# A streaming encoder layer on eight cores: SyncE's order of loads and stores in the projection stage, the split of a core's own tokens, one exponential and the index products moved

## The chip, the cores and the metric

The kernel runs on 8 cores of one Trainium2 chip. All cores run the same program on their own data; they don't exchange anything. The metric is the device time of the slowest core in microseconds. Lower is better.

## The reference

One layer of an encoder. x of the prompt is 2048 tokens by 1024; a sample of 32 new tokens continues a cache of 512.

```python
h = rms_norm(x, attn_norm)
q_lat, kv_lat, kr, qb, kb, vb, iq, ik, iw = split(h @ w_in)      # 384,256,32,512,128,128,512,64,8 columns
qa = rms_norm(q_lat) @ w_q_b                                     # 8 heads of 64 + 32 rotary
c_kv, k_rope = rms_norm(kv_lat), rope(kr)
qB, kB, iq, ik = partial_rope(qb), partial_rope(kb), partial_rope(iq), partial_rope(ik)
kv = concat(cache, c_kv) @ w_kv_b
o_a = softmax(chunk-causal(q_nope k_nope + q_rope k_rope)) v     # group A, dense
score = sum_h iw[h] * relu(iq[h] . ik)                           # group B: indexer
o_b = attention over the top 256 (sample: 136) keys by score
x = x + concat(o_a, o_b) @ w_o
x = x + (silu(h2 @ w_gate) * (h2 @ w_up)) @ w_down               # h2 = rms_norm(x)
return rms_norm(x), and the new c_kv, k_rope, kB, vB, ik
```

All products of the projection are made in three terms, from a high and a low part of each operand (`split_products`, L50 to L54), so every operand needs ScalarE for its high part and VectorE or GpSimd for its low part.

## The kernel before

The program is `project`, then `attend_prompt`, `mix_out` and `ffn`, one behind the other. Only `project` is touched, and in it also `sample_attention`, whose pieces it interleaves.

`project` computes the keys of all tokens on each core, and the queries of the core's own 260 tokens (two blocks of 128 and 4 of the sample). It goes through `N` = 17 items: 16 prompt tiles and, third, the sample's 32 tokens. An item i has a transposed copy (`xt`, two buffers, for the products) and a plain copy (`x`, one buffer, for the mean square). For each item

- SyncE loads both: `load_xt(i)` waits until `cut` and the low part of item i-2 are done, `load_x(i)` until `power(i-1)` has squared the one buffer;
- ScalarE: `cut` makes the high part of `xt` (L828), `power` the sum of squares of x (L836), `take_z` takes the 608 columns of z in two chunks (L861), `rstd` and `z_rstd` the roots. In iteration i it does `take_z(i)`, then the fills of the item, then `cut(i+2)` and `power(i+2)`;
- TensorE: `z_products(i)`, 48 products of 304 columns in two chunks c = 0, 1, then the fills, then `turn_key(i-2)`. The products of item i wait until chunk c of item i-1 is taken;
- VectorE: means, `z_rows`; GpSimd: the low part of `xt` (L798) and `rotate_keys(i-2)`; SyncE: `store_rows(i-2)`, five stores, once the rows are rotated.

The fills (`FILLS`, items 2 to 6) are the queries: twelve weight tiles I0 to I3, L0 to L2, W, B0 to B3 (`WTILES`, 24 products each with the own tokens), lower-case i0 to b3 the turned copy of a tile, X and R norms, A0 to A7 the heads of group A. A weight tile is loaded into one of three buffers (`load_wq(w)` waits until the low part of weight w-3 is made), `high(w)` and `low_weight(w)` split it two weights ahead. The own tokens are loaded once (`own`) and split by `split_own`. A turned tile is added on GpSimd into one of two `z_out` and stored by `store_q`; `store_qa` stores the heads of group A and `q_stored` waits for all these stores.

From item 7 on the pieces j = 0 to 19 of the sample's attention follow, one per half item: j = 0 and 1 need the index queries and weights back from memory (`sample_loads(1)`), j = 2 adds the weighted `rel` over the heads (L225), j = 3 needs `qa` (`sample_loads(2)`), j = 4 makes the scores of group A and VectorE their minimum, the exponential `exps(0)` (L304) follows and j = 5 transposes the probabilities (L206). VectorE searches the sample's threshold bit by bit in pieces 3 to 13. `index_units(i, c)` spreads 16 index products of the first prompt block, each with a relu and an addition, over items 11 and 12, and from item 13 on VectorE does twelve search steps of that block.

Each engine runs its own instructions in the order written; there is one DMA queue, SyncE's.

Of the kernel before, what the change touches and what calls it, by code (L numbers as in the profile page):

```python
# [27 lines left out]
HI, DI = 8, 64  # L28
# [89 lines left out]
def sample_attention(nc, io, scr, m, ident, w_k, mine, p_s, p_x):  # L118
# [172 lines left out]
    def scalar(act):  # L291
        def take(n, to, src):
            act.wait_ge(s_turn, n)
            act.activation(to, src, ACT.Copy).then_inc(s_take, 1)

        def take_probs(n, x):
            w = BL[-1][1]
            act.wait_ge(s_turn, n)
            act.activation(probt[x][:, 0:4, :], p_x[:, 0:4 * R], ACT.Copy).then_inc(s_take, 1)
            act.activation(probt[x][0:w, 4, :], p_x[0:w, 4 * R:5 * R], ACT.Copy).then_inc(s_take, 1)  # L300

        def exps(x):
            act.wait_ge(s_min, x + 1)
            act.activation(prob[x][:, :], prob[x][:, :], ACT.Exp, bias=negm[:, x:x + 1], scale=-1.0, accum_out=rsum[:, x:x + 1]).then_inc(s_exp, 1)  # L304

        def sample_piece(j):
            if j == 0:
                take(1, ikr_t[:, :], p_x[0:DI + ROPE, 0:W])
            if j == 1:
                take(2, lat_t[:, 0, :], p_x[:, 0:W])  # L310
            if j == 2:
                act.wait_ge(s_fold, 1)
                act.activation(score[:, :], p_s[0:R, 0:W], ACT.Copy).then_inc(s_score, 1)
                take(3, lat_t[:, 1, :], p_x[:, 0:W])
            if j == 3:
                act.wait_ge(s_ql, 1)
                act.activation(q_lat[:, :, :], p_s[:, 0:2 * R], ACT.Copy).then_inc(s_qlt, 1)
                take(4, kb_t[:, :], p_x[:, 0:W])
            if j == 5:
                exps(0)  # L320
                take_probs(5, 0)
            if j == 7:
                take(6, mixed_t[:, :, :], p_x[:, 0:2 * R])
            if j == 8:
                act.wait_ge(s_oa, 1)
                a_out = p_s[:, 0:HA * MINE].rearrange("p (k x t) -> p k x t", x=2, t=MINE)
                for x in range(2):
                    rows = slice(x * VA, (x + 1) * VA)
                    act.activation(mine[rows, 0:HA // 2, :], a_out[rows, :, x, :], ACT.Copy).then_inc(s_oat, 1)
            if j == 16:  # L330
                exps(1)
            if j == 17:
                take_probs(7, 1)
            if j == 19:
                act.wait_ge(s_turn, 8)
                b_out = p_x[:, 0:R].rearrange("p (k x t) -> p k x t", x=2, t=MINE)
                for g in range(G):
                    for x in range(2):
                        act.activation(mine[x * DH:(x + 1) * DH, HA // 2 + 2 * g:HA // 2 + 2 * g + 2, :],
                                       b_out[g * DH:(g + 1) * DH, 2 * g:2 * g + 2, x, :], ACT.Copy).then_inc(s_take, 1)  # L340

        return sample_piece
# [80 lines left out]
N = len(ITEMS)  # L423
# [5 lines left out]
INDEX_FROM = 11  # L429
# [6 lines left out]
WTILES = ["I0", "I1", "I2", "I3", "L0", "L1", "L2", "W", "B0", "B1", "B2", "B3"]  # L436
WCOLS = [HI if w == "W" else P for w in WTILES]
WOFF = [KD * sum(WCOLS[:n]) for n in range(len(WTILES) + 1)]
AHEAD_W = 2
# [14 lines left out]
def share(items, slot, slots):  # L454

    if not 0 <= slot < slots:
        return []
    return items[len(items) * slot // slots:len(items) * (slot + 1) // slots]
# [17 lines left out]
def project(nc, io, scr, pre):  # L476


    with ExitStack() as ctx:
# [81 lines left out]

        def index_units(i, c):

            return share(list(range(HI * UNITS)), 2 * (i - INDEX_FROM) + c, 4)

        def searched(i):

# [31 lines left out]
        def filled(eng, f):  # L599
            eng.wait_ge(s_fill, fill_no[f] + 1)  # L600
# [8 lines left out]
        def _(sp):  # L609
# [7 lines left out]
            def load_x(i):  # L617
                if i:
                    sp.wait_ge(s_sq, i)
                sp.dma_start(x[:, :], io["x"][i, :, :]).then_inc(s_x, 16)  # L620

            def load_w(k):
                if k >= S:
                    sp.wait_ge(s_wlo, k - S + 1)
                sp.dma_start(stage[k % S], io["w_keys"][k, :, :]).then_inc(s_w[k % S], 16)
# [66 lines left out]
            load_w(2)  # L692
            load_xt(1)
            for k in range(3, KD):
                load_w(k)
            load_x(0)
            load_xt(2)
            sp.dma_start(own[:, :, :], io["x_own_t"]).then_inc(in_own, 16)
            for src, dst in ((io["g_kv"], g_kv[:, :]), (io["rope16"], rope16[:, :, :, :]), (io["rope32"], rope32[:, :, :, :]),
                             (io["ident"], ident[:, :])):  # L700
                sp.dma_start(dst, src).then_inc(s_const, 16)
            load_x(1)
            load_wq(0)
            for src, dst in ((io["perm"], perm[:, :]), (io["turn16"], turn16[:, :, :]), (io["turn32"], turn32[:, :]),
                             (io["g_q"], g_q[:, :])):
                sp.dma_start(dst, src).then_inc(in_qconst, 16)
            load_wq(1)
            load_x(2)
            load_wq(2)
            for i in range(N):  # L710
                if i + 3 < N:
                    load_xt(i + 3)
                if i > 1:
                    store_rows(i - 2)
                if i == 6:
                    filled(sp, "B3")
                    sample_loads(sp, 0)
                if i == 3:
                    sp.dma_start(wqb[:, :, :, :], io["w_q_b"]).then_inc(in_wqb, 16)
                for f in FILLS.get(i, []):  # L720
                    if f in WTILES and WTILES.index(f) + 3 < len(WTILES):
                        load_wq(WTILES.index(f) + 3)
                    if f == "R":
                        store_iw()
                    if f.upper() in TURNED and f != f.upper():
                        store_q(f.upper())
                if i + 3 < N:
                    load_x(i + 3)
                if i == 6:
                    store_qa()  # L730
                    q_stored()
                    sample_loads(sp, 1)
                if i == 7:
                    sample_loads(sp, 2)
                if i == 8:
                    sample_loads(sp, 3)
                    block_query(q_lo, "iq", 0, in_q)
                    sp.dma_start(iw[:, :], scr["iw"][:, 0:P].rearrange("h t -> t h"), allow_slow_non_contiguous=True).then_inc(in_iw, 16)
                    sp.dma_start(bias, io["bias"][0, :, :]).then_inc(in_bias, 16)
                    sp.dma_start(at["iw"][:, :], scr["iw"][:, P:2 * P].rearrange("h t -> t h"), allow_slow_non_contiguous=True).then_inc(s_biw, 16)  # L740
                if 0 <= i - BOOT_FROM < 3:
                    load_attend(i - BOOT_FROM)
# [77 lines left out]
        def _(act):  # L820
# [101 lines left out]
            for k in range(KD):  # L922
                if k == 3:
                    cut(1)
                act.wait_ge(s_w[k % S], 16 * (k // S + 1))
                act.activation(wk_hi[:, k, :], stage[k % S], ACT.Copy, scale=g_attn[:, k:k + 1]).then_inc(s_whi, 1)
            power(0)
            rstd(0)
            for i in range(N):
                take_z(i)  # L930
                if i == 0:
                    cut(2)
                    power(1)
                else:
                    z_rstd(i - 1)
# [3 lines left out]
                    power(2)  # L939
                if i + 1 < N:  # L940
                    rstd(i + 1)
                if i == 1:
                    split_own()
                for f in FILLS.get(i, []):
                    take_fill(f)
                if 1 <= i < N - 2:
# [154 lines left out]
        def _(dve):  # L1101
# [134 lines left out]
            for i in range(N):  # L1236
                for c in range(2):
                    for q in index_units(i, c):
                        index_add(q)
                    if c == 0:  # L1240
                        for j in pieces(i, c):
                            sample_piece(j)
                z_means(i)
                if i == 0:
                    mean(1)
                    dve.wait_ge(s_const, 16 * 4)
                else:
                    z_rows(i - 1)
                if i == N - 1:
                    z_rows(i)  # L1250
                if i == 1:
                    mean(2)
                    split_own()
                    for w in range(AHEAD_W):
                        low_weight(w)
                for f in FILLS.get(i, []):
                    take_fill(f)
                if 1 <= i < N - 2:
                    mean(i + 2)
                if keys_taken(i) is not None:  # L1260
                    split_keys(keys_taken(i))
                for j in pieces(i, 1):
                    sample_piece(j)
                for n in searched(i):
                    steps[n][1]()
# [1132 lines left out]
```

## Time and profile before

| | before |
|---|---|
| median of 2 runs | 839.61 us (838.96 to 840.26) |
| profiled execution | 842.9 us, span of its slowest core 841.0 us |
| spans of the eight cores | 831.2 to 841.0 us |
| granted clock of the eight cores | 0.928 to 0.947 |
| busy in the span | PE 732.7 us (87%), DVE 496.8 (59%), ACT 393.0 (47%), POOL 274.8 (33%) |

PE is TensorE's products, DVE VectorE, ACT ScalarE, POOL GpSimd, SP SyncE. The page's own times are of one execution on the slowest core; the difference of 842.9 and 841.0 us lies around the span. The granted clock is the share of 2.4 GHz that TensorE was given.

### The profile page before, as it was taken

The numbers are of one execution on the slowest core, as the hardware profiler recorded it, in microseconds if no ns is written. First come the engines' busy times: TensorE is split into PE (matmuls) and PEld (weight loads), VectorE is DVE, ScalarE is ACT, GpSimd is POOL, SyncE is SP. The second block draws the span as 40 slices with busy tenths as digits, with TensorE's granted clock in tenths as the row PEclk, the third lists the DMA queues.
The fourth block names the chain that finished last, engine by engine and source line by source line (L and its number), as shares of the span: only waits on it lengthen the run. The fifth ranks groups of instructions, "written<-read, shape, count | busy, mean of one in ns | idle before, by whom it ended". The sixth has DMA issues, their size and how long they took to land. (4 is left out here: it accounts for less than half of the span.)

```text
span 841.0 us, 12886 instructions; the slowest of 8 cores (831.2 to 841.0 us)
## 1 busy us (share of the span) xinstructions
PE 732.7 (87%) x4843; PEld 657.5 (78%) x4843; DVE 496.8 (59%) x916; ACT 393.0 (47%) x668; POOL 274.8 (33%) x327
## 2 busy tenths in 40 slices
PE   5796899877896586798899999999798999999994
PEld 5796799656786454576667779899798999999994
DVE  4342434244788699966869998533244666667332
ACT  5651344434444453664635446566245343444542
POOL 0142246333246332400110000770023656555650
PEclk9898799787996789999979999999799999999998
DMA  8745535572244270005000005000527666555641
GB/s 264 257 128 190 170 98 170 133 198 74 77 129 142 64 175 26 1 1 101 11 9 2 1 1 200 1 2 1 146 56 197 180 165 186 159 162 167 187 130 52
DMA packets 113526, 92.76 MB, mean 110 GB/s; under 512 B 18188, under 2 KB 102996, under 8 KB 112728
## 3 DMA queue, kind: packets, MB, share of 16 engines
q1 hardware_dynamic: 113464, 91.93, 38.9%
q8 instruction: 39, 0.64, 0.3%
q14 instruction: 23, 0.19, 0.1%
HBM read 81.82 MB, written 8.00 MB: 107 GB/s over the span
## 5 line engine op out<-in xcount | busy, mean ns | idle before, releaser
L1896 POOL TENSOR_TENSOR fw_w_lo<-fh_stage,fw_w_hi 128x1024 fp32r<-128x1024 f32 (+1 forms) x38 | 111.0, 2921 | 109.6 <-ACT fw_w_hi L1889 109.6
L52 PE MATMUL pj_zp<-pj_wk_hi,pj_xt_hi 128*128 128x304 f32 x256 | 87.2, 340 | 16.7 <-DVE pj_wk_lo L1232 10.0
L52 PE MATMUL ff_bank<-fh_h_hi,fw_w_hi 128*128 128x260 f32 x352 | 100.0, 284 | 0.9 <-PEq L77 0.8
L54 PE MATMUL ff_bank<-fh_h_hi,fw_w_lo 128*128 128x260 f32 x352 | 100.0, 284 | 0.0
L53 PE MATMUL ff_bank<-fh_h_lo,fw_w_hi 128*128 128x260 f32 x352 | 99.9, 284 | 0.0
L1628 ACT ACTIVATE pre_probt<-at_p_t 128x512 f32<-128x512 f32 x96 | 52.3, 595 | 77.7 <-PE at_p_t L1515 77.5
L53 PE MATMUL pj_zp<-pj_wk_lo,pj_xt_hi 128*128 128x304 f32 x256 | 84.3, 329 | 0.0
L54 PE MATMUL pj_zp<-pj_wk_hi,pj_xt_lo 128*128 128x304 f32 x256 | 83.5, 326 | 0.0
L798 POOL TENSOR_TENSOR pj_xt_lo<-pj_xt,pj_xt_hi 128x1024 fp32r<-128x1024 f32 x15 | 35.9, 2396 | 128.3 <-ACT pj_xt_hi L828 102.2
L1889 ACT ACTIVATE fw_w_hi<-fh_stage 128x2048 fp32r<-128x2048 f32 (+1 forms) x38 | 64.0, 1685 | 28.0 <-PE ff_bank L54 20.6
L1896 DVE TENSOR_TENSOR fw_w_lo<-fh_stage,fw_w_hi 128x1024 fp32r<-128x1024 f32 (+1 forms) x38 | 45.4, 1197 | 49.2 <-ACT fw_w_hi L1889 49.2
L93 DVE TENSOR_SCALAR_CACHE_REDUCE at_rel<-at_score,pre_bits 128x2048 bf16<-128x2048 f32 x31 | 72.6, 2343 | 0.2
L52 PEld LDWEIGHTS pj_zp<-pj_wk_hi,pj_xt_hi 128*128 128x128 f32 x256 | 55.0, 215 | 19.5 <-issue 17.8
L52 PEld LDWEIGHTS ff_bank<-fh_h_hi,fw_w_hi 128*128 128x128 f32 x352 | 66.8, 190 | 1.5 <-issue 1.2
L54 PEld LDWEIGHTS ff_bank<-fh_h_hi,fw_w_lo 128*128 128x128 f32 x352 | 66.9, 190 | 0.0
L53 PEld LDWEIGHTS ff_bank<-fh_h_lo,fw_w_hi 128*128 128x128 f32 x352 | 66.8, 190 | 0.0
L1620 ACT ACTIVATE at_prob<-at_prob,at_st 128x1024 f32<-128x1024 f32 x48 | 53.3, 1145 | 13.6 <-DVE at_st L1771 13.6
L1530 PEld LDWEIGHTS at_p_o<-at_VA,pre_probt 128*128 128x128 f32 x384 | 49.7, 204 | 9.6 <-issue 8.4
L53 PEld LDWEIGHTS pj_zp<-pj_wk_lo,pj_xt_hi 128*128 128x128 f32 x256 | 55.1, 215 | 0.8
L54 PEld LDWEIGHTS pj_zp<-pj_wk_hi,pj_xt_lo 128*128 128x128 f32 x256 | 54.7, 214 | 0.0
L1515 PE MATMUL at_p_t<-pre_ident,at_prob 128*128 128x128 f32 x384 | 51.9, 280 | 2.4 <-ACT at_prob L1620 2.4
L52 PE MATMUL ff_bank<-fw_a_hi,fw_w_hi 128*128 128x260 f32 x176 | 50.6, 287 | 0.8 <-DVE fw_w_lo L1896 0.3
(345 smaller groups left out, 1865.6 us busy)
## 6 DMA issues: line engine op xcount, KB each, us to landing
fh_stage<-in_w_gate SPq DMA_DIRECT2D x22, 512.0 KB, 4.1
fh_stage<-in_w_up SPq DMA_DIRECT2D x22, 512.0 KB, 5.3
fh_stage<-in_w_down SPq DMA_DIRECT2D x16, 704.0 KB, 5.3
pj_xt<-in_xT SPq DMA_DIRECT2D x17, 512.0 KB, 5.1
pj_x<-in_x SPq DMA_DIRECT2D x17, 512.0 KB, 4.2
pq_w<-in_w_q SPq DMA_DIRECT2D x11, 512.0 KB, 5.7
wo_raw<-in_w_o SPq DMA_DIRECT2D x8, 512.0 KB, 9.2
out_p_latent<-pj_zk SPq DMA_DIRECT2D x16, 128.0 KB, 1.8
```

The lines of the kernel that those rows point to most:

```text
L52: pe.matmul(out, lhs[0], rhs[0], start=start, stop=False)
L53: pe.matmul(out, lhs[0], rhs[1], start=False, stop=False)
L54: return pe.matmul(out, lhs[1], rhs[0], start=False, stop=stop)
L93: step(dve.tensor_scalar(hit, score, thr, 0.0, ALU.is_ge, ALU.add, cnt))
L798: pool.tensor_tensor(xt_lo[n % 2][:, :, :], xt[n % 2][:, :, :], xt_hi[n % 2][:, :, :].bitcast(F32), ALU.subtract).then_inc(s_lo_pool, 1)
L1515: mm = pe.transpose(p_t[t_turn.at(n, f) % 2][:, b * P:(b + 1) * P], prob[h % 2][:, a + b * P:a + (b + 1) * P], ident[:, :])
L1530: mm = pe.matmul(to, probt[t_turn.at(n, f) % 2][:, b, :], vals, start=blk == 0, stop=blk == t.W // P - 1)
L1620: act.activation(to, to, ACT.Exp, bias=negm[:, n * H + h:n * H + h + 1], scale=-1.0).then_inc(t_exp.sem, 1)
L1628: act.activation(probt[a][:, :, :], p_t[a][:, :], ACT.Copy).then_inc(t_pt.sem, 1)
L1889: act.activation(self.w_hi[u % DEPTH][:, 0:w], self.stage[u % DEPTH][:, 0:w], ACT.Copy).then_inc(self.s_whi, 1)
L1896: eng.tensor_tensor(self.w_lo[a][:, at], self.stage[a][:, at], self.w_hi[a][:, at].bitcast(F32), ALU.subtract).then_inc(self.s_wlo[half], 1)
```

## The change

SyncE's order in `project` is rewritten. x(0) is loaded ahead of the last two key weights; x and xt are loaded one item later relative to the stores (x one item ahead, xt two, where both were three ahead); a query weight's load stands where its buffer comes free (five weights ahead in the list, where it was three), a turned tile's store one fill later. The sample's first two groups of loads go out at item 6 before the heads of group A are stored; that store, the wait for it and the third group follow at item 7, behind the stores of item 5. ScalarE and VectorE split the own tokens in iteration 0, ahead of `power(1)` and `mean(1)`, where it was iteration 1; `power(0)` stands ahead of the last key weight. `exps(0)` moves from piece 5 to piece 4, and the index products start at the second chunk of item 11 and end in the first of item 13.

```diff
-            if j == 5:
+            if j == 4:
                 exps(0)
+            if j == 5:
                 take_probs(5, 0)
@@ index_units
-            return share(list(range(HI * UNITS)), 2 * (i - INDEX_FROM) + c, 4)
+            return share(list(range(HI * UNITS)), 2 * (i - INDEX_FROM) + c - 1, 4)
@@ SyncE
             for k in range(3, KD):
+                if k == 6:
+                    load_x(0)
                 load_w(k)
-            load_x(0)
             load_xt(2)
             sp.dma_start(own[:, :, :], io["x_own_t"]).then_inc(in_own, 16)
...
+            load_wq(0)
             load_x(1)
-            load_wq(0)
...
             load_wq(1)
-            load_x(2)
             load_wq(2)
-            for i in range(N):
-                if i + 3 < N:
-                    load_xt(i + 3)
+            store_later = [None]
+
+            def flush():
+                if store_later[0]:
+                    store_q(store_later[0])
+                store_later[0] = None
+
+            for i in range(1, N):
+                if i + 1 < N:
+                    load_x(i + 1)
+                if i + 2 < N and i > 0:
+                    load_xt(i + 2)
+                if i == 1:
+                    load_wq(3)
+                    load_wq(4)
                 if i > 1:
                     store_rows(i - 2)
-                if i == 6:
-                    filled(sp, "B3")
-                    sample_loads(sp, 0)
                 if i == 3:
                     sp.dma_start(wqb[:, :, :, :], io["w_q_b"]).then_inc(in_wqb, 16)
                 for f in FILLS.get(i, []):
-                    if f in WTILES and WTILES.index(f) + 3 < len(WTILES):
-                        load_wq(WTILES.index(f) + 3)
+                    if f in WTILES and WTILES.index(f) + 5 < len(WTILES):
+                        load_wq(WTILES.index(f) + 5)
                     if f == "R":
                         store_iw()
+                    if f not in WTILES or f[0] in "LW":
+                        flush()
                     if f.upper() in TURNED and f != f.upper():
-                        store_q(f.upper())
-                if i + 3 < N:
-                    load_x(i + 3)
+                        store_later[0] = f.upper()
                 if i == 6:
+                    flush()
+                    for a in range(2):
+                        sp.wait_ge(s_qst[a], 16 * 2)
+                    sp.wait_ge(s_wst, 32)
+                    sample_loads(sp, 0)
+                    sample_loads(sp, 1)
+                if i == 7:
                     store_qa()
                     q_stored()
-                    sample_loads(sp, 1)
-                if i == 7:
                     sample_loads(sp, 2)
@@ ScalarE
                 if k == 3:
                     cut(1)
+                if k == 7:
+                    power(0)
...
-            power(0)
             rstd(0)
...
                 if i == 0:
                     cut(2)
+                    split_own()
                     power(1)
...
-                if i == 1:
-                    split_own()
@@ VectorE
                 if i == 0:
+                    split_own()
+                    for w in range(AHEAD_W):
+                        low_weight(w)
                     mean(1)
...
                 if i == 1:
                     mean(2)
-                    split_own()
-                    for w in range(AHEAD_W):
-                        low_weight(w)
```

## Rows read from the trace of the kernel before

**Rows 1.** The page's first line

```profile
span 841.0 us, 12886 instructions; the slowest of 8 cores (831.2 to 841.0 us)
```

**Rows 2.** Timeline of VectorE, then its busy time (count), clock, DMA in a window

```profile
205.20 0.69 DVE L1138 TENSOR_TENSOR pre_KI<-pj_kbank,pre_KI 64x512 fp32r<-64x512 f32 x1
...
289.06 0.69 DVE L1138 TENSOR_TENSOR pre_KI<-pj_kbank,pre_KI 64x512 fp32r<-64x512 f32 x1
...
205.20:289.80 84.60, 68.67 (x190) 0.84 0.38 111
```

**Rows 3.** Waits of TensorE from 0 to 320: total us, times, longest

```profile
PE pj_pb L52 <- DVE pq_w_lo L1162: 14.5, 3, 7.8
...
PE pj_pb L206 <- ACT pj_sample_prob L304: 8.6, 2, 5.4
...
PE pj_ibank L1030 <- DVE pre_KI L1138: 4.7, 1, 4.7
PE pj_pb L217 <- DMA pj_sample_qi<-scr_iq: 3.7, 1, 3.7
```

**Rows 4.** Timeline of TensorE: start, us, instruction, [idle before, releaser]

```profile
29.19 0.38 PE L52 MATMUL pj_zp<-pj_wk_hi,pj_xt_hi 128*128 128x304 f32 x1 [2.83 <-ACT pj_zk L861]
...
40.30 0.56 PE L52 MATMUL pj_pb<-pq_y_hi,pq_w_hi 128*128 128x260 f32 x1 [2.65 <-DVE pq_w_lo L1162]
...
47.95 0.47 PE L52 MATMUL pj_pb<-pq_y_hi,pq_w_hi 128*128 128x260 f32 x1
...
51.01 0.60 PE L1072 MATMUL pj_pb<-pq_z_q,pq_perm 128*128 128x260 f32 x2
...
82.61 0.56 PE L52 MATMUL pj_pb<-pq_y_hi,pq_w_hi 128*128 128x260 f32 x1 [7.77 <-DVE pq_w_lo L1162]
...
99.59 0.56 PE L52 MATMUL pj_pb<-pq_y_hi,pq_w_hi 128*128 128x260 f32 x1 [4.07 <-DVE pq_w_lo L1162]
...
104.89 0.30 PE L52 MATMUL pj_zp<-pj_wk_hi,pj_xt_hi 128*128 128x304 f32 x1
...
139.32 0.38 PE L52 MATMUL pj_zp<-pj_wk_hi,pj_xt_hi 128*128 128x304 f32 x1
...
158.53 1.10 PE L225 MATMUL pj_pb<-pj_sample_rel,pj_sample_fold 32*32 32x512 f32 x4
```

**Rows 5.** Timeline of ScalarE

```profile
24.10 1.04 ACT L828 ACTIVATE pj_xt_hi<-pj_xt 128x1024 fp32r<-128x1024 f32 x1
...
34.62 3.32 ACT L884 ACTIVATE pq_y_hi<-pq_own,pj_g_attn 128x260 fp32r<-128x260 f32 x8
...
41.57 1.04 ACT L828 ACTIVATE pj_xt_hi<-pj_xt 128x1024 fp32r<-128x1024 f32 x1
...
80.15 1.06 ACT L894 ACTIVATE pq_w_hi<-pq_w 128x1024 fp32r<-128x1024 f32 x1 [15.12 <-DMA pq_w<-in_w_q]
```

**Rows 6.** Timeline of SyncE's issues: start, us of the issue

```profile
72.51 0.70 SPq L633 DMA_DIRECT2D pq_w<-in_w_q  x1
...
141.88 0.35 SPq L620 DMA_DIRECT2D pj_x<-in_x  x1
142.33 0.38 SPq L658 DMA_DIRECT2D scr_qa<-pq_own  x1
...
150.20 0.37 SPq L642 DMA_DIRECT2D out_p_latent<-pj_zk  x1
...
152.13 0.47 SPq L642 DMA_DIRECT2D out_p_ik<-pj_zk  x1
```

**Rows 7.** Part 5 of the page: GpSimd's low part of xt, busy, mean ns

```profile
L798 POOL TENSOR_TENSOR pj_xt_lo<-pj_xt,pj_xt_hi 128x1024 fp32r<-128x1024 f32 x15 | 35.9, 2396 | 128.3 <-ACT pj_xt_hi L828 102.2
```

**Rows 8.** Landing of the x loads, then DMA issues of 0 to 320: KB, us

```profile
DMA to landing us min/median/max: 3.1/4.2/10.7
...
scr_qa<-pq_own SPq DMA_DIRECT2D x1, 780.0 KB, 5.7
```

**Rows 9.** Groups by line, VectorE, 200 to 240: one addition of an index product

```profile
L1150 DVE SCALAR_TENSOR_TENSOR pre_score<-pj_rel,pj_iws,pre_score 128x512 f32<-128x512 f32 x14 | 10.3, 750 | 4.2 <-ACT pj_rel L859 3.9
```

More of the change, by code:

```diff
@@ L318, in sample_piece @@
                 take(4, kb_t[:, :], p_x[:, 0:W])
+            if j == 4:
+                exps(0)
             if j == 5:
-                exps(0)
                 take_probs(5, 0)
```

## The prediction

> **What bounds the kernel now.** I read first the header of the page, then the waits of TensorE in the stage that the change edits, then the timelines around them. The span is 841.0 us [rows 1] and all that the diff touches lies in `project`. VectorE's last step there starts at 289.06 [rows 2]; the attention behind it cannot start before `project` ends, and nothing behind is edited, so the change is worth what it moves 289.06. The waits of TensorE up to 320 us list what can be won: 14.5 us for the low part of the query weights, 8.6 for sample probabilities, 4.7 for the split keys, 3.7 for the sample's index queries [rows 3]. The timeline of TensorE says where: the brackets at 29.19 (2.83), 40.30 (2.65), 82.61 (7.77) and 99.59 (4.07) [rows 4].
>
> The biggest is no transfer limit. ScalarE waits 15.12 us until 80.15 for a query weight [rows 5] whose issue is at 72.51 [rows 6]: SyncE was held in its own queue, by row loads three items ahead and by stores of turned queries. From about 205 on another engine matters. VectorE splits the second group of keys at 205.20 and the last at 289.06; in the 84.6 us from there to 289.8 it is busy 68.67 [rows 2], in short dependent steps whose hand-over gaps are not counted, so it is nearer to full than 81%. A gain ahead of 205 arrives at the end only as far as VectorE's work starts earlier.
>
> **Part 1, the start (`split_own` ahead of `power(1)`).** ScalarE's block from `own` to the second weight split runs from 34.62 to 41.57, 7.0 us. It now starts behind `cut(2)`, 24.10+1.04 = 25.1 [rows 5], and ends near 32.3, as the second weight has to land. Then come `power(1)`, about 1.2, and VectorE's low part and mean, together to 34.3; the first chunk of item 1 is taken by 35. TensorE's products of item 2 wait for this take: they started at 29.19 [rows 4] and now start at about 35.2: **+6.0**. In return fill I0 finds its weights, -2.65, and runs warm: cold, fill B0 took 104.89-99.59 = 5.3 us, warm a fill takes 51.01-47.95 = 3.06 [rows 4]; I0 was cold for a part, so between 0 and 2.2, I take 1.3. Net +2.1. That x(0) is loaded ahead of two key weights and squared before the last split is put at nothing: the cover is the products of items 0 and 1, which run to 29.19-2.83 = 26.36 [rows 4]. Without that cover it would cost the 1.2 of `power`.
>
> **Part 2, weights five ahead.** Loads 3 and 4 go out at about 35, load 5 as soon as its buffer is split, near 49 instead of 72.51 [rows 6]. The waits at L1 (7.77) and B0 (4.07) go [rows 4], and with them two cold fills, 2 x 2.2. New: x is loaded only one item ahead, so `power(5)` waits for its row load, and the low part of weight W comes 0.6 late. Sum -7.8-4.1-4.5+0.6 = **-15.8**; in all -13.7 when item 5's products start (104.89 becomes 91.2), and so still at item 7, where 139.32 [rows 4] becomes about 125.7. The stores one fill later are put at nothing: each still lands before its `z_out` is written again, two turned tiles on; the cover is at least one fill, 3.06, and if it went, 1 to 2 us for a store's landing.
> A fill ran at 1.2 GHz behind a stall of 4.07, and in 3.06, at 2.4, without one. The Trainium skill (TensorE: Matmul & The Clock Gate, "HAM oscillation — how this bites in real kernels") says that a wait for a transfer that is long enough brings the lower clock back and is paid each time. By it the two removed waits give 4.5 more and the new one below takes 2 again; the sum without either would be 2.5 us smaller, 832.
>
> **Part 3, sample loads.** The index queries are fetched at item 6, ahead of `qa`'s store; their wait of 3.7 goes [rows 3], less 1.1 because x(8), issued behind eleven sample loads, holds ScalarE ahead of the take of the first transposed keys. With 0.6 for a warm start -3.2, together -16.9: the fold product of 158.53 [rows 4] could run at 141.6.
> It will not, and to this step I gave most weight. SyncE's new order is x(8), xT(9), the stores of item 5, `store_qa`, `q_stored`, the w_k and qa loads, and only then x(9), which before went out at 141.88, ahead of the qa store at 142.33 [rows 6]. Worked out: the query heads end at 125.7; a low part of 2.4 [rows 7] behind the next cut and GpSimd's rotation of like length bring the rows of item 5 to about 132; five stores take 152.13+0.47-150.20 = 2.4 [rows 6], 134.5; the qa store lands 5.7 later [rows 8], 140.6 with its issue; three loads, 142.5. x(9) lands at 147 to 148 (median 4.2 [rows 8], behind three loads). ScalarE wants it near 138. Behind that instruction stand, on ScalarE, the take of the transposed latents and, through `mean(9)` on VectorE, the weighting of `rel`, for which the fold product waits. So TensorE resumes at about 150.5: **+8.9**, and cold, +1.9. Left: -6.1. From below the wait costs 4 (stores of item 5 out at once), from above 15 (a landing of 10.7 [rows 8]); I take the middle, which the median supports.
> The Trainium skill (DMA: Bandwidth & Descriptors, "Anatomy of one DMA") puts a DMA at 2.0 us plus bytes over 436e3 per us; by that estimate the 780 KB of the qa store land in 3.8 us, the wait is 1.9 shorter and the end 828. The row has 5.7 [rows 8], and it is used.
>
> **Part 4, `exps(0)` one piece earlier.** The exponential no longer stands behind ScalarE's cut and power of item 9. The stall of 5.4, the longer of two that make 8.6 [rows 3], goes, and the next 24 products are warm, -2.5 (2.2 for 260 columns, by 304/260), but the transposed probabilities are taken behind ScalarE's iteration, +1.2: **-6.7**, in all -12.8.
>
> **Part 5, index products half a slot later.** The wait of 4.7 for the keys [rows 3] is covered by the first chunk of item 11. But x(12), again only one item ahead, is about 2 us late, so the keys are split at 194.2, 11.0 earlier than 205.20 [rows 2], not 12.8. From there VectorE's 84.6 us count. They hold the same steps; of the sixteen additions of 0.75 [rows 9] four move from item 11 to item 13, where nothing is idle. From below that costs nothing, as no step is added; from above 4 x 0.75 and a late x(15), 2. I take +1, nearer to nothing since VectorE has 16 us that are not busy: **-10.0** at 289.06.
>
> **Sum:** +2.1-15.8-3.2+8.9+1.9-6.7 = -12.8 at TensorE; +1.8 on the way to VectorE; +1.0 there: -10.0. The profiled execution took 842.9 for its span of 841.0; the median of the runs is 839.6. So 832.9 profiled and **830** as a median.
>
> **Rivals.**
> 1. *The tail follows TensorE, and x(9) costs only the lower 4.* For it: VectorE's 16 us that are not busy [rows 2]. Against: its steps wait on each other. The end then moves by 12.8+5 = 18: 822. Chance 0.2.
> 2. *Row loads one ahead are late in every slot of the tail.* For it: stores and loads share SyncE. Against: a slot is longer than a landing of 4.2 [rows 8]. With 1 us in each of seven slots the gain falls to 3: 837. Chance 0.15.
> 3. *Slower.* The same mechanism as the one that decides: from a landing of about 8 us on, `power(i+2)` is late by the excess in each of ten slots, passed on in full; at 10.7, the longest row load [rows 8], that is 27 against the 10 gained: 857. Against: the median. Chance 0.05.
> That the weights still come late is excluded: nothing but the buffer holds them in the new order.
>
> The forecast has 0.6. Faster by over 2% (below 822.8) needs rival 1 whole, 0.16; 2% is about what a measurement of this kernel can tell from no change; slower by over 2% has 0.03. The range of 819 to 837 takes in rivals 1 and 2 and leaves out the third.
>
> **What would show it.** Right: no wait for `pq_w_lo` above 1 us; item 2's products from about 35; ScalarE waiting for x up to 147 and TensorE 7 to 11 us at the fold product; no wait for `sample_prob` the first time; keys split near 194; VectorE's last split near 279. Wrong: the fold product without a wait (then 822), ScalarE waiting for x in every slot (then 837 and more), or VectorE idle after 200 by many us.

## The result, and the profile after

The changed kernel takes 0.9952 of the time of the kernel before (95% interval 0.9936 to 0.9968): 838.4 us against 842.0 in the median of some 30 runs each, about 4 us less. The forecast was 0.9886, 830 us. It started from 839.6 for the kernel before, which these runs put at 842.0: of the 8.4 us between 830 and 838.4, some 2.4 are that start and some 6 the change. Profiled it took 836.0 us with a span of 834.2, against 842.9 and 841.0 [rows 1]. The medians take in every execution and the ratio only undisturbed ones, and where two cores of one die ran at a lower granted clock inside a compared stretch, the mean of the other six is given beside that of all eight.

The waits of TensorE and ScalarE on core 0 (the slowest) up to 320 us: engine, line and tile that waited, what it waited for, us in total, times, longest.

```profile
PE pj_pb L225 <- DVE pj_sample_rel L380: 11.0, 1, 11.0
PE pj_pb L206 <- ACT pj_sample_prob L304: 9.8, 1, 9.8
PE pj_zp L52 <- ACT pj_zk L876: 9.6, 1, 9.6
PE pj_ibank L1045 <- ACT pj_rel L874: 7.1, 5, 3.6
PE pj_pb L52 <- DVE pq_w_lo L1177: 4.5, 2, 2.9
...
ACT pj_x L851 <- DMA pj_x<-in_x: 50.9, 11, 12.0
```

Against [rows 3]: the wait for the weights' low parts fell from 14.5 to 4.5 us, those for the keys and for the index queries are gone. But ScalarE now waits 50.9 us, 11 times, for rows of x; in the kernel before this same line read 5.0 us in 3 waits:

```profile
ACT pj_x L836 <- DMA pj_x<-in_x: 5.0, 3, 2.8
```

The wait for the sample's probabilities has changed its place. The first one, 5.36 us in the kernel before, is gone; the 9.8 us are those of the second exponential, for which the kernel before waited 3.28:

```profile
264.73 0.69 PE L206 MATMUL pj_pb<-pre_ident,pj_sample_prob 32*128 32x32 f32 x5 [9.79 <-ACT pj_sample_prob L304]
```

Where the rows are awaited, ScalarE's timeline of core 0 tells (start, duration, instruction, bracket with the idle time before it):

```profile
46.79 1.06 ACT L851 ACTIVATE pj_x<-pj_x 128x1024 f32<-128x1024 f32 x1 [4.81 <-DMA pj_x<-in_x]
65.34 1.06 ACT L851 ACTIVATE pj_x<-pj_x 128x1024 f32<-128x1024 f32 x1 [8.00 <-DMA pj_x<-in_x]
84.97 1.06 ACT L851 ACTIVATE pj_x<-pj_x 128x1024 f32<-128x1024 f32 x1 [8.37 <-DMA pj_x<-in_x]
...
137.22 1.06 ACT L851 ACTIVATE pj_x<-pj_x 128x1024 f32<-128x1024 f32 x1 [3.02 <-DMA pj_x<-in_x]
154.67 1.06 ACT L851 ACTIVATE pj_x<-pj_x 128x1024 f32<-128x1024 f32 x1 [12.01 <-DMA pj_x<-in_x]
...
258.34 1.06 ACT L851 ACTIVATE pj_x<-pj_x 128x1024 f32<-128x1024 f32 x1 [5.72 <-DMA pj_x<-in_x]
```

These are power(3), (4), (5), (8), (9) and (16); power(2), (7), (12), (14) and (15) wait 1.3 to 2.3 us each. SyncE's issues say why the loads came late:

```profile
52.05 5.99 SPq L634 DMA_DIRECT2D pq_w<-in_w_q  x2
58.08 0.43 SPq L621 DMA_DIRECT2D pj_x<-in_x  x1
...
142.08 0.37 SPq L659 DMA_DIRECT2D scr_qa<-pq_own  x1
146.67 1.17 SPq L184 DMA_DIRECT2D lt_rows<-in_w_kT  x2
147.88 0.64 SPq L185 DMA_DIRECT2D pj_sample_qa<-scr_qa  x1
148.56 0.64 SPq L621 DMA_DIRECT2D pj_x<-in_x  x1
```

x(4) stands behind two weight loads of which the second waits for its buffer, x(9) behind the landing of the `qa` store. TensorE's and VectorE's milestones of the same core, to be held against [rows 2, 4]:

```profile
36.10 0.59 PE L52 MATMUL pj_zp<-pj_wk_hi,pj_xt_hi 128*128 128x304 f32 x1 [9.56 <-ACT pj_zk L876]
...
98.28 0.30 PE L52 MATMUL pj_zp<-pj_wk_hi,pj_xt_hi 128*128 128x304 f32 x1
...
132.71 0.38 PE L52 MATMUL pj_zp<-pj_wk_hi,pj_xt_hi 128*128 128x304 f32 x1
...
157.09 1.03 PE L225 MATMUL pj_pb<-pj_sample_rel,pj_sample_fold 32*32 32x512 f32 x1 [11.04 <-DVE pj_sample_rel L380]
```

```profile
200.11 0.69 DVE L1153 TENSOR_TENSOR pre_KI<-pj_kbank,pre_KI 64x512 fp32r<-64x512 f32 x1
...
287.91 0.68 DVE L1153 TENSOR_TENSOR pre_KI<-pj_kbank,pre_KI 64x512 fp32r<-64x512 f32 x1
```

Item 5's products start 6.6 us earlier (98.28 for 104.89), item 7's again 6.6 (132.71 for 139.32), the fold product 1.4, the split of the keys 5.1, and VectorE's last split 1.2 (287.91 for 289.06). On this core the gain is made by item 5 and between the fold product and the keys, where the first exponential was moved, and it is given back between item 7 and the fold product, where x(9) is late, and in VectorE's stretch behind the keys, which is 87.8 us long instead of 83.9.

### The profile page after: what moved, and what is told of

Same layout as the page of the kernel before. It is cut to its first block and busy times, and to the rows that moved or that the text cites. A ratio compares the mean times of both kernels' runs of the same rounds, so it can differ in the third digit from the quotient of the medians.

```text
span 834.2 us, 12886 instructions; the slowest of 8 cores (826.0 to 834.2 us)
## 1 busy us (share of the span) xinstructions
PE 721.8 (87%) x4843; PEld 646.3 (77%) x4843; DVE 497.7 (60%) x916; ACT 392.2 (47%) x668; POOL 270.1 (32%) x327
## 5 line engine op out<-in xcount | busy, mean ns | idle before, releaser
L1545 PEld LDWEIGHTS at_p_o<-at_VA,pre_probt 128*128 128x128 f32 x384 | 47.9, 198 | 8.7 <-issue 7.9
```

The costliest lines, as they stand in the source:

```text
L1545: mm = pe.matmul(to, probt[t_turn.at(n, f) % 2][:, b, :], vals, start=blk == 0, stop=blk == t.W // P - 1)
```

## The experiments

One core scatters by 4 us from execution to execution, so the measure is the mean over the eight cores of four readings of the profiled execution: the start of the fold product (L225, the weighted `rel` added over the heads), of the second group's key split and of the attention's first product, and the time from that product to the end ("behind"). In the changed kernel, for instance, the attention starts at 290.0, 284.0, 287.6, 289.7, 283.1, 287.0, 280.6 and 285.4: mean 285.9. Within one kernel the cores lie up to 10 us apart, and e8 and e9, the same kernel twice, differ by 1.1 in this mean, so a difference of 2 between two such means is near what they can tell. Both kernels and all twelve runs, and the ratio of their time to that of the kernel before with its interval:

```
                                        fold   keys  attention  behind   ratio (95%)
before                                 159.5  205.6  291.5      544.4    1
changed                                154.8  197.4  285.9      544.0    0.9952 (0.9936 to 0.9968)
e1 rows before sample loads            146.5  187.1  272.1      543.1    0.9795 (0.9753 to 0.9837)
e2 rows before weights                 142.2  183.6  269.3      543.8    0.9749 (0.9698 to 0.9800)
e3 start undone                        159.7  201.4  290.4      544.6    0.9982 (0.9944 to 1.0020)
e4 index shift undone                  154.2  197.4  293.0      543.9    1.0034 (0.9977 to 1.0091)
e5 x(9) alone                          145.7  193.3  283.2      544.4    0.9924 (0.9854 to 0.9993)
e6 before, exponentials early          160.8  199.1  284.4      543.7    0.9878 (0.9659 to 1.0096)
e7 weights three ahead                 158.1  200.6  290.0      551.9    0.9955 (0.9893 to 1.0016)
e8 rows at item start                  138.4  179.5  263.9      558.1    0.9717 (0.9618 to 0.9817)
e9 the same again                      139.1  180.3  265.0      544.0    0.9696 (0.9657 to 0.9735)
e10 e9, index shift undone             138.7  181.2  267.3      542.8    0.9685 (0.9642 to 0.9728)
e11 e9, start undone                   140.5  182.1  267.1      546.2    0.9699 (0.9666 to 0.9732)
e12 e9, weights three ahead            150.3  192.0  276.7      544.1    0.9792 (0.9756 to 0.9828)
```

**e1, row loads ahead of the sample's loads.**

```diff
-                if i + 1 < N:
-                    load_x(i + 1)
+                if i == 1:
+                    load_x(2)
...
+                if i + 2 < N:
+                    load_x(i + 2)
                 if i == 6:
                     flush()
```

> The changed kernel with one move: each row load x(i+2) is issued at the end of the fills of item i, so from item 7 on ahead of the qa store, of the sample's loads, of the index queries and of the loads for the attention (up to item 6 its place is unchanged but for the sample loads). Theory A (late row loads give the gain back): x(9) goes out near 138 instead of 148.56, ScalarE's wait of 12.0 for it falls below 4, the fold product moves from 157.09 to about 149, the keys are split near 195 instead of 200.1, and attention starts 4 to 6 us earlier: 833 us where the changed kernel has 838. Theory B (VectorE's dependent steps after 200 set the end by themselves, 87.8 us with whatever comes before them): the fold product moves as in A, but attention starts within 1 us of 290.0, and the time stays at 838. Theory C (the sample's own loads, now behind the row load's wait for power(8), become late in its place): the fold product does not move by more than 3.

Measured: x(9) issued at 138.35 on core 0, the fold product 8.3 us earlier, the keys 10.3, the attention 13.8, the time 2.05% under the kernel before. Theory A in direction, and more than it said: the attention moves further than the fold product, so there is more than x(9) in it. B and C are out.

**e2, row loads ahead of the weights too.** As e1, with `load_x(i + 2)` ahead of the loop over the fills.

> The changed kernel with each row load x(i+2) issued ahead of the fills of item i, so neither behind a weight load that waits for its buffer nor behind the sample's loads. Theory A: ScalarE's waits of 8.0 at power(4) and 8.4 at power(5) go, item 5's products start near 91 to 93 instead of 98.28, the fold product near 143 to 146, and the time falls to 830 to 833. Rival (the weights need the queue first: the row load's wait for power(i+1) holds the weight loads behind it): TensorE's waits for the low part of the query weights go back up from 4.5 us to over 10, item 5's products stay at 97 to 99, and only what the first experiment wins is left, about 833 to 835.

Measured: the waits at power(4) and (5) shrink from 8.0 and 8.4 to nothing and 1.4; the wait for the weights' low parts, 4.5 in the changed kernel, is no longer among core 0's waits, so the rival is out. The fold product is at 142.2, a little below A's 143 to 146, attention 2.8 earlier than in e1, and the time 0.9749, lower than A said.

**e3, the start undone.**

```diff
                 if i == 0:
                     cut(2)
-                    split_own()
                     power(1)
...
+                if i == 1:
+                    split_own()
```

(and the same on VectorE; `power(0)` back behind the last key weight; the order of loads stays)

> The changed kernel with its start undone: own tokens split in item 1 as before, power(0) behind the last key weight; order of loads, weights five ahead and all else as changed. Theory A (the start costs what it shows, 6.9 us at item 2's products against 2.65 of I0's wait and some warmth): item 2's products start at 29 to 30, I0 waits again 2 to 3 us, item 5's products are 2 to 3 us earlier than 98.28, and the time is 1 to 3 us below the changed kernel. Rival (the start only moves the same work of ScalarE and VectorE, and what comes later is set by the weights' low parts and row loads): item 5's products stay within 1 us and the time within 0.1%.

Measured: attention 4.5 us later, the fold product 4.9. Both theories miss: the early split is a gain at the attention. In time it is not clear of noise (0.9982 against 0.9952, with overlapping intervals).

**e4, the index shift undone.**

```diff
-            return share(list(range(HI * UNITS)), 2 * (i - INDEX_FROM) + c - 1, 4)
+            return share(list(range(HI * UNITS)), 2 * (i - INDEX_FROM) + c, 4)
```

> The changed kernel with its sixteen index products back in items 11 and 12. Theory A (the shift costs at VectorE: waits of TensorE and ScalarE for adds in item 13 and 87.8 instead of 83.9 us from the keys to the end): the wait for split keys comes back at TensorE with about 4 us at item 11, the keys are split within 1 us of 200.1, ScalarE's waits for the adds fall from 7.1 to about 3, and attention starts 0 to 3 us earlier; time 835 to 838. Rival (the shift is worth the wait that it covers): attention starts 2 to 4 us later, 840 to 842.

Measured: the wait for the keys is back (7.0 us on the slowest core, core 1, and 4.7 to 5.0 on the other seven), the keys are split at the same time and the attention starts 7.1 later. The rival, and more.

**e5, x(9) alone moved ahead of the `qa` store.**

```diff
-                if i + 1 < N:
+                if i + 1 < N and i != 8:
                     load_x(i + 1)
...
                 if i == 7:
+                    load_x(9)
                     store_qa()
```

> The changed kernel with a single load moved: x(9) goes out ahead of the qa store, all other row loads stay. All eight cores' mean start of the attention is the measure: changed kernel 285.9 us, first experiment (all row loads ahead of the sample's, the queries' and the attention's loads) 272.1. Theory A (the one wait of 12.0 us at power(9) carries it): the fold product moves by 8, as there, and the attention starts at 276 to 279; time 826 to 830. Rival (the row loads behind the index queries and the attention's loads, items 10 and 14 to 16, carry at least half): the fold product moves by 8 but the attention starts at 279 or later; time 831 or more.

This run decides what e1 left open. The fold product moves by 9.2, as much as in e1, yet the attention only by 2.7 of e1's 13.8. Cores 6 and 7 had a granted clock of 0.73 and 0.72 from 200 to 285 us, the others 0.82 to 0.84; on those six the attention moves by 4.9 of e1's 14.1. The rival, by either count. ScalarE's timeline of core 0:

```profile
143.34 1.06 ACT L852 ACTIVATE pj_x<-pj_x 128x1024 f32<-128x1024 f32 x1 [3.49 <-DMA pj_x<-in_x]
144.30 0.19 ACT L852 ACTIVATION_READ_ACCUMULATOR pj_x<-pj_x 128x1 f32 x1
165.65 1.06 ACT L852 ACTIVATE pj_x<-pj_x 128x1024 f32<-128x1024 f32 x1 [9.49 <-DMA pj_x<-in_x]
```

power(9) waits 3.49 instead of 12.01, and power(10), which had not waited, 9.49: x(10) goes out at 158.71, behind the loads of the index queries and the bias. The 12 us were the symptom of a place in the queue, and the next load stands in such a place too.

**e6, the kernel before with the exponentials one piece earlier.**

```diff
-            if j == 5:
+            if j == 4:
                 exps(0)
+            if j == 5:
                 take_probs(5, 0)
```

> The kernel before with one edit of the change: the first exponentials of the sample one piece earlier. Theory A (the prediction's -6.7 at TensorE, carried on in full): the first wait for the probabilities (5.4 of 8.6 us) goes, the keys are split at 199 to 200 in the mean of the cores where the kernel before has 205.5, and the attention starts at 285 to 286 instead of 291.5. Rival (the wait only moves to the transposed probabilities' take or to the row sums): keys at 203 or later and attention within 2 of 291.5.

Measured: keys 6.4 earlier and attention 7.1, theory A. But cores 6 and 7 had a lower granted clock than the other six in the stretch where this is decided; first core 5, then core 6 (stretch, its length, busy time and instructions of TensorE's products, its weight loads, VectorE, ScalarE and GpSimd, granted clock, DMA share, GB/s):

```profile
100.00:160.00 60.00, 52.61 (x321) 48.54 (x322) 23.66 (x56) 24.36 (x51) 28.11 (x64) 0.90 0.50 145
```

```profile
100.00:160.00 60.00, 53.08 (x304) 49.90 (x304) 21.61 (x47) 23.81 (x50) 24.26 (x52) 0.79 0.43 127
```

Without them the keys are split 8.9 and the attention starts 9.7 earlier (196.7 and 281.7, against 205.6 and 291.4 on the same cores of the kernel before). Either way this one edit of three lines moves the attention more than the whole change does (5.6). Its time was too unsteady to tell (interval 0.966 to 1.010).

**e7, weights three ahead, rows as changed.**

```diff
-                if i == 1:
-                    load_wq(3)
-                    load_wq(4)
...
-                    if f in WTILES and WTILES.index(f) + 5 < len(WTILES):
-                        load_wq(WTILES.index(f) + 5)
+                    if f in WTILES and WTILES.index(f) + 3 < len(WTILES):
+                        load_wq(WTILES.index(f) + 3)
```

> The changed kernel with query weights loaded three ahead as before, instead of five, and row loads one ahead as changed. Theory A (part 2's sum: the stalls at L1 and B0 and two cold fills, 15.8 us): TensorE's wait for the low part of the query weights is over 10 us again, the fold product and the attention's mean start are 6 to 14 us later than the changed kernel's 154.8 and 285.9, time 845 to 852. Rival (the row loads one ahead had already freed the queue and five ahead only lets a weight's buffer wait stand in front of a row load): within 3 us of 285.9, time 836 to 841.

Measured: attention 4.1 later on all cores. Cores 2 and 3 had a granted clock of 0.81 up to 160 us, the others 0.91 to 0.93; on those six it starts 2.8 later, at 287.8, which is the rival's. TensorE's wait for the low parts is 3.8 us on core 0, not over 10, and ScalarE's waits for rows fall from 50.9 to 37.0. So with late rows, five ahead is worth 3 to 4 us at the attention, not 15.8, and nothing that the time shows (0.9955 against 0.9952). Its 551.9 us behind the attention belong to a granted clock of 0.91 to 0.93 there on cores 4 to 7.

**e8 and e9, row loads at the head of the item.** x(i+2) at the head of item i is the place of the kernel before, which had x(i+3) at the end of item i:

```diff
-                if i + 1 < N:
-                    load_x(i + 1)
+                if i == 1:
+                    load_x(2)
+                elif i + 2 < N:
+                    load_x(i + 2)
...
+                if i == 1:
+                    load_x(3)
                 for f in FILLS.get(i, []):
```

> The second experiment's kernel (row load x(i+2) ahead of the fills of item i) with each row load, from item 2 on, moved further up, to the head of the item, ahead of the stores of an earlier item's rows: the kernel before's place. Theory A (the sooner the better): ScalarE's waits for rows fall from 23.9 to under 12 us, attention starts 1 to 4 us earlier than 269.3 in the mean of the cores; time 815 to 819. Rival (the wait for power(i+1) now holds the stores of rows and the weight loads behind it, as in the kernel before): TensorE's waits for the weights' low parts or ScalarE's for a free row buffer grow, attention starts at 269 to 276, 820 to 826.

> The changed kernel with the row loads in the kernel before's place (x(i+2) at the head of item i, x(2) and x(3) at item 1 as they must be), once more, as the base of the three kernels beside it and for its time. Attention's mean start over the cores was 264.3. Theory A (that start is what this kernel does, and behind it 543 to 545 us follow as in the others): attention at 263 to 266, 812 to 816 us, 3% under the kernel before. Rival (its time of 825 is its own, because the attention runs slower behind it): over 820 again.

Measured: attention at 263.9 and 265.0 (the 264.3 in the expectation had some cores' first product read a few us late). By the start of the attention that is theory A in both. The median times, 825.3 and 819.5 us, lie above its ranges; the kernel before, run beside them, had medians of 850.7 and 844.9. In the profiled execution of e8 the attention and what follows took 558 us, and the granted clock of the whole execution was 0.92 on all cores; in e9 it is 544 at 0.95 to 0.96, and the ratios of the two agree. This is the version that beats both kernels: **3.0% under the kernel before**, about 816 us by the ratio. e9 on core 0, waits and milestones:

```profile
ACT pj_x L855 <- DMA pj_x<-in_x: 7.2, 2, 3.6
```

```profile
91.11 0.30 PE L52 MATMUL pj_zp<-pj_wk_hi,pj_xt_hi 128*128 128x304 f32 x1
...
125.54 0.38 PE L52 MATMUL pj_zp<-pj_wk_hi,pj_xt_hi 128*128 128x304 f32 x1
...
138.65 0.61 PE L225 MATMUL pj_pb<-pj_sample_rel,pj_sample_fold 32*32 32x512 f32 x1
```

```profile
179.53 0.68 DVE L1157 TENSOR_TENSOR pre_KI<-pj_kbank,pre_KI 64x512 fp32r<-64x512 f32 x1
```

Rows are awaited 7.2 us instead of 50.9, both times in the first items, and the fold product stands behind no wait.

**e10, e11, e12: e9 less one part each**, with the edits of e4, e3 and e7.

> The kernel with the row loads in the old place, and the index products back in items 11 and 12. Undoing the shift cost 7.1 us of the attention's mean start with late rows. Theory A (the shift covers the wait for the split keys, 7.0 us there, whatever the rows do): attention 5 to 9 us later than the base. Rival (VectorE's chain is what the late rows stretched; with rows on time the shift is worth no more than the 3.9 of the prediction, 4.9 of wait less 1): 0 to 4 later.

> The kernel with the row loads in the old place, and the start as in the kernel before (own tokens split in item 1). With late rows, undoing the start cost 4.5 us. Theory A (the start is a gain: the splits of own tokens and of the first two weights are off the way before the fills begin): attention 3 to 6 us later than the base. Rival (the prediction's +2.1: it delays item 2's products by 6 and gives back 4; its gain of before came through the rows, which stood behind its weights): attention 0 to 3 us earlier.

> The kernel with the row loads in the old place and the weights three ahead: so loads as in the kernel before, with the other edits of the change. With late rows, three instead of five cost about 4 us. Theory A (part 2's sum of 15.8 at TensorE holds once the rows do not take it back): TensorE's wait for the weights' low part is over 10 us again, attention 10 to 16 us later than the base. Rival (the value stays at the 4 seen with late rows, so part 2 was oversized): 2 to 6 later.

Measured against e9's 265.0: +2.3 without the shift (the rival; the wait for the keys is 3.2 us on core 0), +2.0 without the start (neither theory, nearer to A), +11.7 with weights three ahead (A). In e12 the waits for weights return (core 0; the first two rows are TensorE, the last ScalarE):

```profile
PE pj_pb L52 <- ACT pq_w_hi L910: 4.5, 1, 4.5
PE pj_pb L52 <- DVE pq_w_lo L1178: 3.6, 1, 3.6
...
ACT pq_w_hi L910 <- DMA pq_w<-in_w_q: 19.2, 5, 10.8
```

In time, e10 and e11 can't be told from e9; e12 is about 1% slower.

**The account.** With rows on time: weights 11.7, start 2.0, shift 2.3, the last two no larger than what such a difference can tell; the exponentials, taken alone on the kernel before, 7.1, or 9.7 on six cores. That makes 23.1 to 25.7 of the 26.5 by which e9's attention starts ahead of the kernel before's (291.5 less 265.0). The rest is within the scatter of these differences, so of the loads of the sample, the later stores and x(0), which no run took alone, nothing can be said. The place of the row loads takes 20.9 back (285.9 less 265.0): this is one edit, between the changed kernel and e9, and 2.6% in time. 5.6 remain, and that is the result.

## Why the prediction missed

- **Part 1, +2.1: wrong sign.** The piece that was worked out held (item 2's products at 36.10, forecast 35.2). But undoing the start costs 4.5 us with late rows and 2.0, at the edge of what the measure can tell, with rows on time. In e11 item 2's products start at 32.18, 4 us ahead of the changed kernel, and the attention still starts later than in e9. The wait at I0 (2.68 there) is part of it; where the rest lies was not pinned down.
- **Part 2, -15.8: too large**, 11.7 at the attention in e12 against e9. Item 5's products, where the forecast put it, start at 104.64 in e12, 91.99 in e11 and 91.11 in e9 on core 0: 13.5 for the weights and 0.9 for the start. The two errors cancel. So item 5's products were forecast at 91.2 and stand at 91.11 in e9, item 7's at 125.7 and at 125.54. In the changed kernel they are at 98.28 and 132.71. The 7 us between are the row loads; core 0 is the worst of the eight there, and in the mean of the cores they are 3.9 (95.4 against 91.6).
- **Part 3, the failing step: the price of loading x one item ahead was charged at x(9) and hardly elsewhere.** The argument that x is loaded one item ahead, behind waits for other buffers and stores, was made for x(9) only. There it was right in kind and size: a wait of 11.0 at the fold product (forecast 7 to 11), on a schedule already 7 us late, so x(9) went out at 148.56 and not at 142.5. Its price was put at 8.9 for the wait and 1.9 for the clock, once, with 1.1 for x(8) and 2 more at x(12). But x(2) to x(5), x(7) and x(14) to x(16) wait as well, and e5 shows that freeing x(9) alone hands its wait to x(10). The sum for rows was some 13 to 14; measured 20.9. Changed kernel less e9, in the means of the cores, says where: 3.9 at item 5, 15.7 at the fold product, 17.1 at the keys, 20.9 at the attention. So the price of x(9) and x(8) was about right (11.8 between item 5 and the fold product), and what the sum lacked are 3.9 in the first items and most of the 3.8 behind the keys. Part 2 even named the first ("`power(5)` waits for its row load", a wait of 8.37) and charged nothing that shows in the sum.
- **Part 4, -6.7: right in kind.** The first wait went. In size e6 gives 6.4 at the keys and 7.1 at the attention on all cores, 8.9 and 9.7 on the six undisturbed ones, so it may have been too small. The second exponential's wait, which grew from 3.28 to 9.79 us, had no term; it lies in VectorE's stretch behind the keys, and what it costs was not measured.
- **Part 5: the split of the keys was forecast at 194.2 and came at 200.1** for the reason above. The shift, worth 4.9 less 1, measured 2.3 with rows on time and 7.1 with late rows: it is worth what the late keys make of the wait. VectorE's stretch to the end was to grow by 1 and grew by 3.9, with waits for late row sums in it (from 200 to 290 us VectorE waits 7.5 us for ScalarE's squares of x, in the kernel before 4.7, in e9 2.9); from keys to attention it takes 85.9 us in the kernel before, 88.5 in the changed one, and 84.7 in e9.
- **The rivals.** The second, rows late in every slot, is nearest to what was found, 11 late rows of 17, and its 837 is the number that came closest. That is partly luck: its 7 us for the tail are more than the 3.8 behind the keys, and it had none of the 3.9 ahead of item 5. What was said against it, that a slot is longer than a landing, did not protect, as the loads were issued late. The first fell: x(9) cost more, not less. The third's threshold of a landing of 8 us wasn't the point: landings had a median of 6.1, and what was late was the issue.

On the two places where a rule was weighed. The `qa` store of 780 KB landed in 4.4 us in the changed kernel, 5.9 in e1 and 4.4 in e9. The Trainium skill (DMA: Bandwidth & Descriptors, "Anatomy of one DMA — SWDGE (gpsimd) path") gives 3.8 by its formula, a fit to transfers that GpSimd issues, where this store is SyncE's; each of these rows is longer. And the lower clock behind a wait was there again, in the stretches behind the start of the fold product, of the changed kernel and then of e9 (columns as in e6):

```profile
157.09:163.00 5.91, 5.91 (x20) 4.09 (x20) 1.00 (x4) 1.24 (x2) 0.00 (x0) 0.50 0.97 202
```

```profile
138.00:140.00 2.00, 2.00 (x13) 1.13 (x12) 0.00 (x0) 0.72 (x2) 1.84 (x11) 1.00 0.20 75
```

Behind the wait of 11.04 us the clock stands at 0.50, 1.2 GHz, and the first fold product takes 1.03 us; in e9, with no wait, it is 1.00 and 0.61 us. The Trainium skill (TensorE: Matmul & The Clock Gate, "HAM oscillation — how this bites in real kernels") says of a long wait for a transfer that the work behind it starts at the lower clock. Here TensorE waited for VectorE, which stood behind a late row, and the trace agrees; the clock is thus one of the ways in which a late row costs more than its own wait.

## What to carry to other kernels

When a queue is reordered, every load in it gets a new place, also those that aren't the aim: list for each of them the waits that now stand ahead of it, in every iteration, and not only where one is seen to hurt. A single-buffered load that is needed once per iteration goes to the place where its issue waits for nothing but its own buffer. And a wait removed at one such load must be followed to the next before it is counted as gained: moving x(9) alone won 9 us at the fold product and 3 to 5 at the attention.

## What the runs showed that was not expected

The landing of the same 512 KB row load is not the same in the kernels. From the line of tile x up to 320 us, core 0, first in the changed kernel, then in e9:

```profile
DMA to landing us min/median/max: 3.3/6.1/10.7
```

```profile
DMA to landing us min/median/max: 3.3/4.6/10.7
```

The kernel before had 4.2 [rows 8]. Transposed rows or stores that go out beside the load may slow it, but both the changed kernel and e9 issue the transposed rows within a microsecond of it (58.08 and 58.61, 58.78 and 59.29 for x(4) and x(5)), so that this alone makes the difference is not shown, and the cause stays open.

The second surprise is that the parts don't add up the same in both settings: five weights ahead is worth 2.8 to 4.1 us with late rows and 11.7 with rows on time, the index shift 7.1 and 2.3, the start 4.5 and 2.0. A part judged while another resource is late is judged wrongly, in either direction.
